# Layer norm at the end of a hybrid decoder layer, split by columns over DVE, TensorE and ScalarE

## The chip, the cores and the metric

The kernel runs on the 8 cores of one Trainium2 chip, all with the same program and without communication between them. The time is the device time of the slowest core in microseconds (us), as a median over runs. Engines: PE is TensorE (PEld its weight loads), DVE is VectorE, ACT is ScalarE, POOL is GpSimd, SP is the sync engine, which only issues DMAs.

## The reference

One decoder layer over x (1 x 1024 x 2048, float32) with a conditioning vector c (2048).

```python
mod = silu(c) @ w_ada + b_ada                      # 2048 -> 3 * 2048
shift, scale, gate = split(mod, 3)
u = x * (1 + scale) + shift
h = u @ w_in                                       # 2048 -> 8704 columns, in seven parts
y_pool = pool_mixer(p_in, w_pool_grp, pool_scale) * silu(p_gate)
y_attn = sliding_window_attention(q, k, v, sinks) * silu(a_gate)
merged = sigmoid(g_pool) * (y_pool @ w_pool_up) + sigmoid(g_attn) * (y_attn @ w_attn_up)
out = merged @ w_out                               # 2048 -> 2048
z = 2 ** 0.25 * x + gate * out
result = (z - mean(z)) * rsqrt(var(z) + 1e-5) * ln_g + ln_b      # over the 2048 columns
```

## The kernel before

Each core computes 128 of the 1024 rows (tokens), which lie on the 128 partitions, and reads all weights. The weights come as one stream of about 152 tiles of 128 x 2048 float32 (1 MB each), in the order of the list `STREAM`, into a ring of eight buffers (`raw`). SP issues them in order (L312 to L329), each as soon as the tile eight places earlier is used up.

Two kinds of tiles are in the stream. "mod" tiles hold rows of `w_ada`; DVE multiplies each by the broadcast silu(c) and sums along the row (`mod_column`, L529), which gives one column of shift, scale or gate. "w" tiles hold 2048 columns' worth of `w_in`, the up projections and `w_out`. In the first stage PE uses them directly in plain float32 (L828 to L840). From the second on each tile is split: ACT rounds it to the fast float32r format (`hi`, L388), DVE subtracts to get the rest (`lo`, L552), and PE adds three products (L773, L774, L778). The order on every engine is written out by hand: each engine has a loop over the tiles with a table `steps` that says after which tile a side job runs.

The end of the program, around the change:

- `ln_g` and `ln_b` come as columns. At the start PE spreads them to rows over all partitions (`spread`, L790, four 128x128 products for each 512 columns) and ACT copies the eight pieces to `g_row` and `b_row` (L400).
- z is made in pieces of 512 columns (the last two of 256): `gated` (L685), `residual` (L692) and `statistics` (L700) on DVE, each piece when its last weight tile has been used.
- The last tiles of the stream are columns of the gate (`last_mod_column`, L542, in two parts) and two halves of the last tile of `w_out` (`last_half`, L1038). PE spreads the last gate columns (L790), ACT copies them (L512), DVE makes the last two pieces of z.
- Layer norm: DVE aggregates the statistics (L739) and adds epsilon (L741), ACT takes the square root (L514), DVE takes the reciprocal (L751) and improves it with one Newton step of three small operations (L754, L758, L761). Two passes go over each of the four 512-column chunks: `scale(n)`, L746, is (z - mean) * g, and L766 is * rstd + b. The small steps lie between the four first passes, the four second passes follow in a row.
- SP stores each chunk (256 KB) when its second pass is done (L335).

```python
            scale(0)
            dve.wait_ge(std_made, 1)
            nc.vector.reciprocal(ln_c[:, 4:5], ln_c[:, 3:4]).then_inc(newton, 1)
            scale(1)
            ...
            for n in range(4):
                cols = slice(n * NB, (n + 1) * NB)
                dve.wait_ge(scaled, n + 1)
                nc.vector.scalar_tensor_tensor(z[:, cols], z[:, cols], ln_c[:, 6:7], b_row[:, cols],
                                               ALU.mult, ALU.add).then_inc(shifted, 1)
```

## Time and profile before

| | us |
|---|---|
| median of 2 runs | 493.27 (493.04 to 493.51) |
| profiled execution, its own time | 494.1 |
| span of its slowest core (core 3) | 492.4 |
| spans of all cores | 487.2 to 492.4 |
| busy: PE, DVE, ACT | 405.3, 334.0, 188.8 |

The profile is of one execution on its slowest core. Its span runs from the first to the last instruction of that core; the execution's own time has 1.7 us more around it. The rows from the trace stand further down.

### The profile page before, as it was taken

Reading aid. Unit: us, or ns where it says so; the run is one execution under the profiler, and the core shown is the slowest. Engines: PE = TensorE matmul, PEld = TensorE weight load, DVE = VectorE, ACT = ScalarE, POOL = GpSimd, SP = SyncE. Lnnn points to the kernel's source line nnn. Section 1 sums busy time; section 2 is a strip of 40 time slices with the busy share of each in tenths; the row PEclk is TensorE's granted clock in tenths of the full one; section 3 lists DMA queues with packets and bytes.
Section 4 is the critical chain, followed back from the end, with each engine's and each line's share of the span. In section 5 each row is a group of like instructions: output and inputs, shape, how many; then the busy total and the mean of one; then the engine's idle time right before and its main releaser. Section 6 shows DMA issues by size and latency. Waiting matters only on the chain.

```text
span 492.4 us, 4311 instructions; the slowest of 8 cores (487.2 to 492.4 us)
## 1 busy us (share of the span) xinstructions
PE 405.3 (82%) x1676; PEld 270.5 (55%) x1676; DVE 334.0 (68%) x321; ACT 188.8 (38%) x194; POOL 7.2 (1%) x26
## 2 busy tenths in 40 slices
PE   4868875877777659896989899997799989999970
PEld 5823322322232224664766678875688867767760
DVE  0456265444626641696988899888677999978977
ACT  2501000000000003563666665544777566766400
POOL 4100000000000000000000000000000000000000
PEclk9989898897989798999899999999799989999987
DMA  8899999999999999999999999999999999999952
GB/s 246 264 347 345 339 339 341 341 333 341 338 343 332 333 347 339 339 336 346 326 326 345 337 343 341 343 343 315 341 345 338 342 343 343 321 335 342 340 195 85
DMA packets 23203, 159.78 MB, mean 325 GB/s; under 512 B 2832, under 2 KB 2960, under 8 KB 4112
## 3 DMA queue, kind: packets, MB, share of 16 engines
q1 hardware_dynamic: 22608, 157.35, 94.1%
q10 hardware_dynamic: 576, 2.17, 1.3%
q8 instruction: 13, 0.21, 0.2%
q14 instruction: 6, 0.05, 0.0%
HBM read 158.46 MB, written 1.05 MB: 324 GB/s over the span
## 4 chain that ended last, share of the span: by engine, by line
DMA 46%; PE 31%; DVE 13%; ACT 5%; issue 3%; SPq 1%; DVEq 0%; ACTq 0%
DMA raw<-w_stream 46%; PE ps L778 6%; PE ps L828 6%; DVE lo L552 5%; PE ps L773 5%; PE ps L774 5%; ACT hi L388 4%; DVE raw L529 3%; PE ps L840 3%; ACT arena L449 1%; PE ps L1004 1%; PE ps L830 1%; DVE arena L602 1%; SPq L329 1%; PE ps L833 1%
## 5 line engine op out<-in xcount | busy, mean ns | idle before, releaser
L552 DVE TENSOR_TENSOR lo<-raw,hi 128x2048 fp32r<-128x2048 f32 x74 | 169.0, 2289 | 50.8 <-ACT hi L388 50.6
L388 ACT CAST hi<-raw 128x2048 fp32r<-128x2048 f32 x74 | 141.2, 1909 | 99.5 <-DMA raw<-w_stream 97.4
L529 DVE CUSTOM_DVE_ANT_0 raw<-raw,c,columns_sb 128x2048 f32<-128x2048 f32 x47 | 110.4, 2348 | 89.2 <-DMA raw<-w_stream 89.2
L828 PE MATMUL ps<-raw,x_in 128*128 128x512 f32 x128 | 77.3, 761 | 45.2 <-DMA raw<-w_stream 27.0
L773 PE MATMUL ps<-hi,u_own 128*128 128x512 f32 (+1 forms) x240 | 96.5, 405 | 12.1 <-ACT hi L388 11.7
L774 PE MATMUL ps<-hi,u_own 128*128 128x512 f32 (+1 forms) x240 | 93.1, 391 | 0.0
L828 PEld LDWEIGHTS ps<-raw,x_in 128*128 128x128 f32 x128 | 29.6, 242 | 86.9 <-DMA raw<-w_stream 52.8
L778 PE MATMUL ps<-lo,u_own 128*128 128x512 f32 (+1 forms) x240 | 66.1, 399 | 5.8 <-DVE lo L552 5.0
L773 PEld LDWEIGHTS ps<-hi,u_own 128*128 128x128 f32 x240 | 46.3, 193 | 26.6 <-ACT hi L388 9.4
L409 ACT CAST u_own<-x_in 128x128 fp32r<-128x128 f32 x16 | 4.8, 298 | 133.9 <-DVE x_in L569 133.9
L778 PEld LDWEIGHTS ps<-lo,u_own 128*128 128x128 f32 x240 | 42.7, 190 | 23.2 <-DVE lo L552 15.6
L774 PEld LDWEIGHTS ps<-hi,u_own 128*128 128x128 f32 x240 | 46.2, 193 | 8.7 <-issue 0.2
L840 PE MATMUL ps<-raw,x_in 128*128 128x512 f32 x64 | 28.5, 599 | 0.0
L773 PE MATMUL ps<-hi,y_t 128*128 128x512 f32 x64 | 25.9, 405 | 1.8 <-ACT hi L388 1.8
L774 PE MATMUL ps<-hi,y_t 128*128 128x512 f32 x64 | 25.7, 401 | 0.0
L840 PEld LDWEIGHTS ps<-raw,x_in 128*128 128x128 f32 x64 | 11.8, 190 | 15.0 <-issue 15.0
L778 PE MATMUL ps<-lo,y_t 128*128 128x512 f32 x64 | 18.0, 404 | 0.1
L830 PE MATMUL ps<-raw,x_in 128*128 128x512 f32 x32 | 16.3, 592 | 0.0
L773 PEld LDWEIGHTS ps<-hi,y_t 128*128 128x128 f32 x64 | 12.3, 192 | 4.8 <-ACT hi L388 2.3
L778 PEld LDWEIGHTS ps<-lo,y_t 128*128 128x128 f32 x64 | 12.3, 197 | 3.5 <-DVE lo L552 0.7
L774 PEld LDWEIGHTS ps<-hi,y_t 128*128 128x128 f32 x64 | 12.3, 192 | 2.5
L790 PE MATMUL ps<-ident,c_act 128*128 128x128 f32 x32 | 6.5, 395 | 6.2 <-DVE c_act L519 6.2
(110 smaller groups left out, 258.2 us busy)
## 6 DMA issues: line engine op xcount, KB each, us to landing
raw<-w_stream SPq DMA_DIRECT2D x146, 1024.0 KB, 19.1
x_in<-xt ACTq DMA_DIRECT2D x2, 1024.0 KB, 10.0
raw<-w_stream SPq DMA_DIRECT2D x3, 512.0 KB, 18.0
arena<-w_grp SPq DMA_DIRECT2D x1, 1024.0 KB, 17.8
out<-z SPq DMA_DIRECT2D x4, 256.0 KB, 2.8
raw<-w_stream SPq DMA_DIRECT2D x2, 256.0 KB, 18.2
early<-consts ACTq DMA_DIRECT2D x1, 64.5 KB, 17.0
columns_sb<-cols SPq DMA_DIRECT2D x1, 52.0 KB, 4.7
```

The lines of the kernel that those rows point to most:

```text
L329: sp.dma_start(raw[:, n % RAW], w_stream[:, n]).then_inc(landed[n % RAW], 16)
L388: nc.scalar.copy(hi[:, m % HI], raw[:, slot(("w", m))]).then_inc(w_hi, 1)
L449: nc.scalar.activation(prob[:, kh % 2, j], prob[:, kh % 2, j], ACT.Exp, bias=negmax[:, h:h + 1], accum_out=den[:, h:h + 1])
L529: nc.vector.tensor_tensor_reduce(out=tile, in0=tile, in1=c2[:], scale=0.5, scalar=bias[:, n:n + 1], op0=ALU.mult, op1=ALU.add, accum_out=m ...
L552: nc.vector.tensor_tensor(lo[:, s], raw[:, s], hi[:, m % HI].bitcast(F32), ALU.subtract).then_inc(w_lo, 1)
L773: nc.tensor.matmul(bank, a_hi, w_hi_part, start=first, stop=False)
L774: nc.tensor.matmul(bank, a_lo, w_hi_part, start=False, stop=False)
L778: return nc.tensor.matmul(bank, a_hi, w_lo_part, start=False, stop=last)
L790: return nc.tensor.matmul(ps[:, bank, at * P:(at + 1) * P], column.broadcast_to([P, P]), ident[:], start=True, stop=True)
L828: nc.tensor.matmul(ps[:, bank], u_full[:, k, T:], raw[:, s, n * NB:(n + 1) * NB], start=k == 0, stop=k == NK - 1)
L830: nc.tensor.matmul(ps[:, 1], u_full[:, k, 0:T], raw[:, s, 0:NB], start=k == 0, stop=k == NK - 1)
L840: ins = nc.tensor.matmul(ps[:, bank], u_full[:, KT * k + kk, T:], raw[:, s, kk * NB:(kk + 1) * NB], start=KT * k + kk == 0, stop=KT * k + ...
```

## The change

The four chunks of the layer norm are treated in two ways.

Chunks 0 and 3 keep their two passes on DVE: `scale` and `shift`.

Chunks 1 and 2 are written as rstd * (g * z - mean * g + std * b). DVE multiplies z by g ahead of the mean (`weighted`, L751 of the new file), chunk 1 after the last split of a weight tile, chunk 2 before the last modulation column. PE copies g * z into PSUM by a product with the identity (`open_sum`, plain float32). Mean and standard deviation are each written as a high part, rounded to float32r, and a low part, three columns for each (`ln_cols`, the high part twice). PE turns these six columns into six rows, ACT copies them to SBUF (`ln_lhs`), and PE adds to the same PSUM bank one float32r product of them with six rows made from -g and b (`ln_rows`, `close_sum`). ACT multiplies each of the two banks by rstd straight into z. SP stores chunks 0, 1 and 3; ACT issues the store of chunk 2.

The rows for g and b of the middle chunks come in as a new small input `ln_in` (6 x 1027), loaded by a DMA on ACT's queue at the start. ACT and DVE split them into parts between the modulation columns of the first stage. Only six pieces instead of eight are spread and copied at the start. The Newton step is written in another form, with all its small operations after the first pass on chunk 0.

```diff
-            for n in range(4):
-
-                sp.wait_ge(shifted, n + 1)
+            def store(n):
                 sp.dma_start(out[:, n * NB:(n + 1) * NB], z[:, n * NB:(n + 1) * NB]).then_inc(stored, 16)
+
+            sp.wait_ge(shifted, 1)
+            store(0)
+            sp.wait_ge(normed, 1)
+            store(1)
+            sp.wait_ge(shifted, 2)
+            store(3)
...
+            act.dma_start(rows_in, ln_in).then_inc(rows_landed, 16)
...
+                if k == 4:
+                    act.wait_ge(rows_landed, 16)
+                    nc.scalar.mul(rows_hi, rows_in[:, 0:2 * NB], row_sign).then_inc(rows_rounded, 1)
+                    act.wait_ge(rows_rounded, 1)
+                    nc.scalar.mul(rows_in[:, 0:2 * NB], rows_in[:, 0:2 * NB], row_low).then_inc(rows_signed, 1)
...
+            nc.scalar.activation(ln_cols[:, 3:6:2].bitcast(F32R), ln_c[:, 2:3].broadcast_to([P, 2]), ACT.Sqrt, scale=4.0
+                                 ).then_inc(std_made, 1)
+            act.wait_ge(ln_turned, 1)
+            nc.scalar.copy(ln_lhs[:], ps[0:6, 5, 0:P]).then_inc(lhs_copied, 1)
+            act.wait_ge(rstd_made, 1)
+            for j, n in enumerate(LN_SUM):
+                act.wait_ge(ln_summed, j + 1)
+                nc.scalar.mul(z[:, n * NB:(n + 1) * NB], ps[:, n], ln_c[:, 8:9]).then_inc(normed, 1)
+            act.wait_ge(normed, 2)
+            act.dma_start(out[:, 2 * NB:3 * NB], z[:, 2 * NB:3 * NB]).then_inc(stored, 16)
...
+                if k == 5:
+                    dve.wait_ge(rows_signed, 1)
+                    nc.vector.scalar_tensor_tensor(ln_rows[:], rows_hi.bitcast(F32), row_pick, rows_in[:, 0:2 * NB],
+                                                   ALU.mult, ALU.add).then_inc(rows_made, 1)
...
+            def weighted(n):
+
+                cols = OUT_COLS[n]
+                dve.wait_ge(ln_copied, 6)
+                dve.wait_ge(stats_made, cols.stop // HALF)
+                nc.vector.tensor_tensor(z[:, cols], z[:, cols], g_row[:, cols], ALU.mult).then_inc(z_scaled, 1)
...
+            steps.setdefault(AT_Z[1] + 3, []).append(lambda: weighted(1))
...
             mod_column(3 * NK - 2)
+            weighted(2)
             last_mod_column()
...
+            def open_sum(j):
+
+                n = LN_SUM[j]
+                pe.wait_ge(z_scaled, j + 1)
+                nc.tensor.matmul(ps[:, n], ident[:], z[:, n * NB:(n + 1) * NB], start=True, stop=False)
+
+            def close_sum(j):
+
+                pe.wait_ge(lhs_copied, 1)
+                pe.wait_ge(rows_made, 1)
+                nc.tensor.matmul(ps[:, LN_SUM[j]], ln_lhs[:], ln_rows[:, j * NB:(j + 1) * NB], start=False, stop=True
+                                 ).then_inc(ln_summed, 1)
+
             spread_last_gate(0)
             last_half(0)
             spread_last_gate(1)
             last_half(1)
+            open_sum(0)
+            open_sum(1)
+            pe.wait_ge(mean_lo, 1)
+            pe.wait_ge(std_lo, 1)
+            nc.tensor.transpose(ps[0:6, 5, 0:P], ln_cols[:], ident[:]).then_inc(ln_turned, 1)
+            close_sum(0)
+            close_sum(1)
```

How DVE's last instructions stand, from the epsilon step (before) and from the copy of the mean behind it (after). Before:

```order
L741 TENSOR_SCALAR ln_c<-ln_c 128x1
L746 SCALAR_TENSOR_TENSOR z<-z,ln_c,g_row 128x512
L751 RECIPROCAL ln_c<-ln_c 128x1
L746 SCALAR_TENSOR_TENSOR z<-z,ln_c,g_row 128x512
L754 SCALAR_TENSOR_TENSOR ln_c<-ln_c 128x1
L746 SCALAR_TENSOR_TENSOR z<-z,ln_c,g_row 128x512
L758 TENSOR_SCALAR ln_c<-ln_c 128x1
L746 SCALAR_TENSOR_TENSOR z<-z,ln_c,g_row 128x512
L761 TENSOR_TENSOR ln_c<-ln_c 128x1
L766 SCALAR_TENSOR_TENSOR z<-z,ln_c,b_row 128x512 x4
```

After (lines of the new file):

```order
L812 CAST ln_cols<-ln_c 128x2
L799 SCALAR_TENSOR_TENSOR z<-z,ln_c,g_row 128x512
L815 RECIPROCAL ln_c<-ln_c 128x1
L817 TENSOR_TENSOR ln_cols<-ln_c,ln_cols 128x1
L821 TENSOR_TENSOR ln_c<-ln_c 128x1
L824 SCALAR_TENSOR_TENSOR ln_cols<-ln_c,ln_cols 128x1
L826 TENSOR_TENSOR ln_c<-ln_c 128x1
L828 TENSOR_SCALAR ln_c<-ln_c 128x1
L830 TENSOR_TENSOR ln_c<-ln_c 128x1
L805 SCALAR_TENSOR_TENSOR z<-z,ln_c,b_row 128x512
L799 SCALAR_TENSOR_TENSOR z<-z,ln_c,g_row 128x512
L805 SCALAR_TENSOR_TENSOR z<-z,ln_c,b_row 128x512
```

Eight wide passes have become four, the small steps stand in a row behind the first of them, and the last pass follows directly the one whose result it takes.

ACT's last instructions, from the last splits of weight tiles on. `ps` is PSUM, `arena` holds the gate row. Before:

```order
L479 ACTIVATE arena<-ps 128x512
L480 ACTIVATE u_own<-ps 128x512
L388 CAST hi<-raw 128x2048 x9
L512 COPY arena<-ps 128x256 x2
L514 ACTIVATE ln_c<-ln_c 128x1
```

After:

```order
L416 CAST hi<-raw 128x2048 x9
L546 COPY arena<-ps 128x256 x2
L548 ACTIVATE ln_c<-ln_c 128x1
L551 ACTIVATE ln_cols<-ln_c 128x2
L554 CAST ln_lhs<-ps 6x128
L558 ACTIVATE z<-ps,ln_c 128x512 x2
L560 DMA out<-z 128x512
```

Behind the square root ACT now has four computing instructions and a store. PE, likewise, has five products behind the last halves of the weights (its list ended with L1038 before).

## Rows read from the trace of the kernel before

**Rows 1.** The page: span, chain that ended last by engine, one costly group.

```profile
span 492.4 us, 4311 instructions; the slowest of 8 cores (487.2 to 492.4 us)
...
DMA 46%; PE 31%; DVE 13%; ACT 5%; issue 3%; SPq 1%; DVEq 0%; ACTq 0%
...
L552 DVE TENSOR_TENSOR lo<-raw,hi 128x2048 fp32r<-128x2048 f32 x74 | 169.0, 2289 | 50.8 <-ACT hi L388 50.6
```

**Rows 2.** The list of cores: span and mean granted clock of TensorE.

```profile
core 3: 492.4 us, clock 0.935
```

**Rows 3.** Windows by stage, core 3: busy time by engine, PEclk, DMA share, GB/s.

```profile
24.60:60.00 35.40, 27.39 (x87) 11.20 (x86) 16.01 (x18) 2.55 (x6) 0.00 (x0) 0.86 1.00 344
60.00:460.00 400.00, 342.93 (x1379) 228.09 (x1378) 287.69 (x259) 171.41 (x166) 0.00 (x0) 0.94 0.99 338
```

**Rows 4.** Timeline of DVE, core 3, before the last tiles: start, us, instruction, wait.

```profile
472.00 2.35 DVE L529 CUSTOM_DVE_ANT_0 raw<-raw,c,columns_sb 128x2048 f32<-128x2048 f32 x1 [0.27 <-DMA raw<-w_stream]
...
476.14 1.28 DVE L542 CUSTOM_DVE_ANT_0 raw<-raw,c,columns_sb 128x1024 f32<-128x1024 f32 x1 [1.77 <-DMA raw<-w_stream]
```

**Rows 5.** Timeline of core 7 at the same place.

```profile
471.29 1.28 DVE L542 CUSTOM_DVE_ANT_0 raw<-raw,c,columns_sb 128x1024 f32<-128x1024 f32 x1 [0.76 <-DMA raw<-w_stream]
```

**Rows 6.** Timeline of core 3 from the aggregated statistics to the stores.

```profile
482.84 0.37 DVE L739 BATCH_NORM_AGGREGATE ln_c<-stats 128x2 f32<-128x48 f32 x1
483.24 0.15 DVE L741 TENSOR_SCALAR ln_c<-ln_c 128x1 f32<-128x1 f32 x1
483.31 0.74 DVE L746 SCALAR_TENSOR_TENSOR z<-z,ln_c,g_row 128x512 f32<-128x512 f32 x1
483.43 0.20 ACT L514 ACTIVATE ln_c<-ln_c 128x1 f32<-128x1 f32 x1 [2.71 <-DVE ln_c L741]
483.97 0.16 DVE L751 RECIPROCAL ln_c<-ln_c 128x1 f32<-128x1 f32 x1
...
484.70 0.21 DVE L754 SCALAR_TENSOR_TENSOR ln_c<-ln_c 128x1 f32<-128x1 f32 x1
...
486.21 0.15 DVE L761 TENSOR_TENSOR ln_c<-ln_c 128x1 f32<-128x1 f32 x1
486.40 2.74 DVE L766 SCALAR_TENSOR_TENSOR z<-z,ln_c,b_row 128x512 f32<-128x512 f32 x4
487.18 2.32 SPq L335 DMA_DIRECT2D out<-z  x4
```

**Rows 7.** Timeline of core 3: transposes and their copy, one float32r product, PE's last products.

```profile
22.26 0.42 PEld L785 LDWEIGHTS ps<-ident,x_in 128*128 128x128 f32 x4 [0.88 <-issue]
...
22.95 0.59 ACT L407 COPY z<-ps 128x512 f32<-128x512 f32 x1 [0.76 <-PE ps L785]
...
455.44 0.19 PEld L773 LDWEIGHTS ps<-hi,u_own 128*128 128x128 f32 x1
455.65 0.39 PE L773 MATMUL ps<-hi,u_own 128*128 128x512 f32 x1
...
480.15 1.03 PE L1038 MATMUL ps<-raw,arena 128*128 128x256 f32 x4
```

**Rows 8.** Windows behind PE's end, core 3 and then core 0 (PEclk is third from last).

```profile
486.00:487.00 1.00, 0.00 (x0) 0.00 (x0) 0.96 (x3) 0.00 (x0) 0.00 (x0) 0.61 0.00 0
...
478.00:479.00 1.00, 0.00 (x0) 0.00 (x0) 0.97 (x5) 0.20 (x1) 0.00 (x0) 0.62 0.00 0
```

**Rows 9.** Groups of ACT's instructions by form: count, busy us, mean ns.

```profile
L479 ACT ACTIVATE arena<-ps 128x512 f32<-128x512 f32 x2 | 1.2, 589 | 0.0
...
L512 ACT COPY arena<-ps 128x256 f32<-128x256 f32 x2 | 0.7, 372 | 15.0 <-PE ps L790 15.0
```

**Rows 10.** The stores of core 3: landing times, and windows (last: DMA share, GB/s).

```profile
DMA to landing us min/median/max: 2.5/2.8/2.9
...
488.50:489.00 0.50, 0.00 (x0) 0.00 (x0) 0.50 (x1) 0.00 (x0) 0.00 (x0) 0.50 1.03 381
...
491.00:491.50 0.50, 0.00 (x0) 0.00 (x0) 0.00 (x0) 0.00 (x0) 0.00 (x0) 0.50 0.26 90
```

More of the change, by code:

```diff
@@ L112, with hybrid_layer @@
 AT_Z = (68, 70)
-def hybrid_layer(nc, xt, cols_in, consts, sinks, w_stream, w_grp, out):
+def hybrid_layer(nc, xt, cols_in, consts, sinks, ln_in, w_stream, w_grp, out):
     with ExitStack() as ctx:
@@ L181, in hybrid_layer @@
         pooled_t = q_t
+        rows_in = arena[0:6, 0:2 * NB + 3]
+        rows_hi = arena[0:6, 4096:4096 + 2 * NB].bitcast(F32R)
+        row_sign, row_low, row_pick = (rows_in[:, 2 * NB + n:2 * NB + n + 1] for n in range(3))
         wg = arena[:, 8704:10752].rearrange("p (g c n) -> p g c n", g=4, c=2)
@@ L267, in hybrid_layer @@
         newton = sem("newton")
+        z_scaled = sem("z_scaled")
+        mean_hi = sem("mean_hi")
+        mean_lo = sem("mean_lo")
+        std_lo = sem("std_lo")
+        ln_turned = sem("ln_turned")
+        lhs_copied = sem("lhs_copied")
+        rstd_made = sem("rstd_made")
+        ln_summed = sem("ln_summed")
+        normed = sem("normed")
         scaled = sem("scaled")
@@ L397, in _ @@
                 nc.scalar.copy(pscale[:, n * NB:(n + 1) * NB], ps[:, 4 + n]).then_inc(pscale_made, 1)
-            for n in range(8):
+            for n in range(6):
+                row = g_row[:, n * NB:(n + 1) * NB] if n < 4 else b_row[:, (n - 4) * NB:(n - 3) * NB]
                 act.wait_ge(ln_spread, n + 1)
-                nc.scalar.copy((g_row, b_row)[n // 4][:, n % 4 * NB:(n % 4 + 1) * NB], ps[:, ln_bank(n)]
-                               ).then_inc(ln_copied, 1)
+                nc.scalar.copy(row, ps[:, ln_bank(n)]).then_inc(ln_copied, 1)
             for k in range(NK):
@@ L803, in _ @@
                 ins.then_inc(pscale_spread, 1)
[L804 to L807 removed]
+            for n in range(6):
+                if n >= 2:
                     pe.wait_ge(c2_made, n - 1)
+                col, at = (g_col, 4 * n) if n < 4 else (b_col, 4 * LN_DIRECT[n - 4])
                 for j in range(4):
[L810 removed]
+                    ins = spread(ln_bank(n), j, col[:, at + j:at + j + 1])
                 ins.then_inc(ln_spread, 1)
             pe.wait_ge(pscale_made, 2)
[L814 removed]
+            pe.wait_ge(ln_copied, 6)
             for m, (stage, chunk, k) in enumerate(WEIGHTS[:N1]):
```

70 lines of the change are left out of this document (42 added, 28 removed).

## The prediction

> **What bounds the kernel now.** I read the page first: the span is 492.4 us, and the chain that ended last is 46% DMA, which is all the weight stream [rows 1]. The list of cores says that the profile is of core 3, the one that sets the time [rows 2]. The windows by stage say where which limit holds: from 24.6 to 460 us the 16 DMA engines are 99 to 100% busy at 338 to 344 GB/s [rows 3]. No compute saved there is worth anything. What follows the last landing is a serial end, and the change works in it: the layer norm after the last statistics. There the timeline shows DVE without a gap [rows 6]: the aggregate at 482.84, four passes of (z - mean) * g with the small steps of the Newton iteration in between, four passes of * rstd + b from 486.40 to 489.14, and a store behind each of these. The first store is issued at 487.18, the last at about 489.2 (the group of four ends at 489.50, each issue is some 0.34 long). The last question is what bounds from the first store to the end: the windows over the stores show the DMA engines full from 488.0 to about 491.0 (six windows of 0.5 us at 85 to 110%, 103% in the one shown) and still at 26% in the half microsecond after [rows 10]. So the end is not "last pass plus a store's latency": the four 256 KB stores are themselves transfer-bound, at about 0.77 us each.
>
> That gives a rule for the end, with constants from this trace: first store of a dense group issued, +0.8 until its data moves (487.18 to about 488.0), +0.77 for each store, +1.3 from there to the end of the span. For before: 487.18 + 0.8 + 4 x 0.77 + 1.3 = 492.36, against 492.4.
>
> **The DVE part.** Pitches: a small operation with nothing to wait for costs 0.07 (483.24 to 483.31), a 512-column pass 0.66 to the next start and 0.74 to its own end, a small operation that the next one waits for 0.19 (486.21 to 486.40), a three-operand one 0.21 long [rows 6]. New order from the variance at 483.24: mean copied 483.31, pass on chunk 0 at 483.38, reciprocal 484.04 (its square root is done at 483.63), low half of the mean 484.11, first product 484.25, low half of the square root 484.44 to 484.65, three more small steps to 485.14, then the second pass on chunk 0 until 485.88, the first on chunk 3 from 485.80 to 486.54, and the second, which now waits for the one directly ahead, from 486.58 to 487.33. DVE is through 1.8 us sooner than 489.14: four passes fewer (4 x 0.66 to 0.74, about 2.8) against about 1.0 of small steps that no longer lie between passes.
>
> **The TensorE and ScalarE part.** The bottom of this path is the low half of the square root, 484.65. Then: transpose of six columns. The nearest row is four transposes, 22.26 (weight load) to 22.95 (the copy by ACT starts), 0.69 for four [rows 7]; for one I take 0.4. ACT copies 6x128 out of PSUM: 128x256 takes 0.37 and 128x512 0.59 [rows 9], so 0.26 by that slope, plus 0.04 for each handover. The closing product: weight load at 455.44, matmul of 512 columns from 455.65 for 0.39, so 0.60 at full clock [rows 7]. Then ACT multiplies 128x512 out of PSUM by a column: 0.59 [rows 9]. Sum: 484.65 + 0.04 + 0.4 + 0.26 + 0.04 + 0.60 + 0.04 = 486.03; first middle chunk done at 486.62, its store issued at 486.66; second done at about 487.2, its store issued by ACT at about 487.3 (chunk 3's by SP at 487.4).
>
> The unknown is TensorE's clock there. Before, PE ends at 481.18 [rows 7] and its granted clock falls to 1.2 GHz during 486 to 487; on core 0 PE ended at 476.0 and the clock fell during 478 to 479, 2 to 3 us later [rows 8]. After, the two opening products (identity times z, plain fp32) run behind the last weights, from 481.2 to about 482.9 at full clock, so PE pauses for 1.8 us and may find either clock. At half clock the transpose and the closing product take about 0.2 and 0.4 more. Bounds for the first middle store: 486.66 and 487.3. I take 486.9, nearer to the full clock, since on core 3 the clock held for 5 us of idling. The opening products themselves are covered: even at 1.2 GHz they would take twice 1.7 and end at 484.6, when the transpose is first wanted.
>
> **The end after.** Store 0 leaves at about 485.9 and is through at 487.5. The three others form the dense group: 486.9 + 0.8 + 3 x 0.77 + 1.3 = 491.3, with the bounds 491.1 and 491.7. Against 492.4 that is 1.1 less (0.7 to 1.3). What of DVE's 1.8 us is not in it goes into the queue of stores: three stores within 0.7 us need 2.3 us of transfer, and before they were spaced at about their own length.
>
> The Trainium skill, in DMA: Bandwidth & Descriptors, section Issuing engines are not separate DMA queues, says that starting DMAs on several engines saves only the starting engine's time, as they run on the same 16 engines. By that rule the store moved to ACT's queue gives no transfer time back, and the end stays at 491.3; the busy shares at the stores agree, though no row of before has two queues storing at once.
>
> **Edits away from the end.** Two multiplications by g are moved ahead of the last tile. The one on chunk 1 goes before the modulation column that ends at about 469.5, the one on chunk 2 before the last column's first part. Each is a 128x512 pass of 0.68 at most. They are covered by DVE's waits for the stream: 0.27 before 472.00 and 1.77 before 476.14 [rows 4], 2.04 against 1.36. Cost nothing on core 3; on core 7 the wait before the last column is 0.76 [rows 5] and 0.6 would show, but that core's span is the 487.2 of the page's range, 5 us shorter [rows 1]. Without cover they cost 1.36. At the start two row spreads and two copies fall away (ACT 2 x 0.59 us [rows 9]): the first weights wait for their landing, and the stream bounds everything, so nothing. ACT's two and DVE's one operation on six rows: at most 1.2 us each (twice ACT's 0.59; half of DVE's 2.29 for 2048 columns [rows 1]) in a stage in which both wait for the stream; the ring of eight 1 MB tiles covers them.
>
> The new input is 6 rows of 4,108 bytes, 24.6 KB, in the stream's time. At the 338 GB/s of [rows 3] that is 0.07 us if all engines share it. I take 0.1 with its completion.
>
> The Trainium skill, same page, section Why a DMA increments its semaphore by 16 and not by 1, says that a transfer is split over the largest count up to 16 that divides its outer dimension, here six engines. Then an engine carries one row, and at a sixteenth of 338 GB/s that is an estimated 0.19 us on six engines which every tile also needs. The sum would lose 0.2 in place of 0.1. No row of before can tell the two apart.
>
> **Sum.** 1.1 - 0.1 = 1.0 less. Against the profiled execution (494.1, of which 492.4 is span) that is 493.1; against the median of the runs, 493.27, it is **492.3**.
>
> **Rivals.** *The stores are not the bound.* If two queues or a shorter burst let them overlap, the end is the last issue, 487.4, plus the landing's 2.8 [rows 10] and the 0.35 from there to the span's end: 490.6, a gain of 1.8, less 0.1: **491.6**. For: the landing of a store grew only from 2.5 to 2.9. Against: engines at 100%.
>
> *The gain is drowned.* The time is of the slowest of eight cores, whose stream ends within 5 us of each other for reasons outside this change; another input shifts addresses and the order in which the cores are served. If the slowest core's last tile lands 1 us later, nothing is seen: **493.2**. For: the spans lie between 487.2 and 492.4 [rows 1]. Against: the runs of before lie within 0.5 us.
>
> *Slower: the moved multiplications come onto the path.* If the slowest core's last column lands without the wait of [rows 4], DVE reaches it up to 1.36 late and everything behind it shifts: 1.36 - 1.0 = 0.4 more, **493.7**. It decides against the change when the two waits together are under 0.4 us. They are 2.04 on core 3; 0.76 is the least that I found on any core, so this is unlikely.
>
> TensorE's chain at half clock in all of its parts (0.7 instead of 1.1, so 492.7) belongs to the forecast's own range.
>
> **How the numbers follow.** Forecast (492.0 to 492.7) 0.6; stores not the bound 0.12; drowned 0.2; slower 0.08. The range for 8 in 10 takes in the first two and most of the third: 491.4 to 493.5. A change of 1 us is 0.2% here; a gain or loss over 2% is 9.9 us, and about 2% is what such a measurement tells from no change. No case comes near it, so 0.98 for within 2%, and 0.01 for each side.
>
> **What would show it.** Right: DVE's last pass about 4.1 us after the variance step instead of 5.9; the opening products ending before the transpose; ACT's first product with rstd about 3.4 us after the variance; three stores within 0.7 us with the DMA engines full for about 2.3 us, and landings that grow from one to the next (2.5 to over 3 us). Wrong: a transpose or closing product of well over 0.6, an ACT table load in the end, a gap on DVE before its last pass, a first part of the last column that waits for DVE and not for its landing, or a stream that ends at another time than in [rows 4].

## The result and the profile after

The changed kernel takes 492.16 us (median of 18 runs, 491.1 to 496.1), the kernel before 493.35 us beside it (16 runs, 492.69 to 494.64). The ratio is 0.9974, 95% interval 0.9965 to 0.9984: 1.3 us less, with an interval of 0.8 to 1.7. The ratio leaves out two runs of the changed kernel (496.1 and 495.7) in which the clock of some cores was lower. In two later comparisons of the same two kernels, on two chips, it was 0.9977 (0.9966 to 0.9989) and 0.9965 (0.9951 to 0.9978). The profiled execution took 492.65 us with a span of 490.9, where before it was 494.1 with 492.4.

The page of the changed kernel (core 5) has the same shape as [rows 1]: the stream leads, one instruction form of DVE costs what it did, and the stores are now three on SP's queue and one on ACT's. Their lines end with the median from issue to landing, in us.

```profile
span 490.9 us, 4308 instructions; the slowest of 8 cores (485.3 to 490.9 us)
...
DMA 52%; PE 23%; DVE 14%; ACT 6%; issue 4%; SPq 0%; DVEq 0%; ACTq 0%
...
L598 DVE TENSOR_TENSOR lo<-raw,hi 128x2048 fp32r<-128x2048 f32 x74 | 169.1, 2289 | 52.4 <-ACT hi L416 52.2
...
out<-z SPq DMA_DIRECT2D x3, 256.0 KB, 2.7
...
out<-z ACTq DMA_DIRECT2D x1, 256.0 KB, 3.5
```

The end of the kernel, core 5, answers to [rows 6]. The variance step is the row at 482.67, where before it was 483.24. Columns: start, us, instruction, wait.

```profile
482.67 0.15 DVE L811 TENSOR_SCALAR ln_c<-ln_c 128x1 f32<-128x1 f32 x1
...
483.85 0.22 DVE L824 SCALAR_TENSOR_TENSOR ln_cols<-ln_c,ln_cols 128x1 f32<-128x1 f32 x1
484.21 0.27 PE L1129 MATMUL ps<-ident,ln_cols 128*6 128x128 f32 x1 [1.82 <-DVE ln_cols L824]
484.52 0.26 ACT L554 CAST ln_lhs<-ps 6x128 fp32r<-6x128 f32 x1 [1.37 <-PE ps L1129]
...
484.83 1.21 PE L1118 MATMUL ps<-ln_rows,ln_lhs 6*128 6x512 f32 x2 [0.34 <-ACT ln_lhs L554]
...
485.33 1.91 SPq L355 DMA_DIRECT2D out<-z  x3
485.71 1.27 ACT L558 ACTIVATE z<-ps,ln_c 128x512 f32<-128x512 f32 x2 [0.94 <-PE ps L1118]
486.00 0.75 DVE L805 SCALAR_TENSOR_TENSOR z<-z,ln_c,b_row 128x512 f32<-128x512 f32 x1
487.01 0.37 ACTq L560 DMA_DIRECT2D out<-z  x1
```

ACT's pair ends at 486.98, 4.3 us behind the variance step, and DVE's last pass at 4.08 (486.75), where before it ended at 5.9. The first store leaves at 2.66 (485.33), before at 3.94. The end of the span is 490.9 - 482.67 = 8.23 us behind the variance step, where core 3 had 9.16 before.

TensorE found the lower clock here. Windows of core 5 (length, busy of PE, PEld, DVE, ACT, POOL, then PEclk, DMA share, GB/s):

```profile
483.00:484.00 1.00, 0.00 (x0) 0.00 (x0) 0.96 (x6) 0.15 (x2) 0.00 (x0) 1.00 0.00 0
484.00:485.00 1.00, 0.44 (x2) 0.26 (x3) 0.90 (x5) 0.26 (x1) 0.00 (x0) 0.82 0.00 0
485.00:486.00 1.00, 1.00 (x2) 0.32 (x2) 0.97 (x2) 0.29 (x1) 0.00 (x0) 0.50 0.00 0
```

After an idle stretch of 1.8 us and the transpose, the granted clock went from 2.4 to 1.2 GHz (the 0.82 of the second window puts that at about 484.6, just ahead of the closing pair at 484.83), and the two closing products took 1.21 us. On core 0 it held at 2.4 GHz, and the same pair took 0.73:

```profile
481.00 0.73 PE L1118 MATMUL ps<-ln_rows,ln_lhs 6*128 6x512 f32 x2 [0.34 <-ACT ln_lhs L554]
481.51 1.78 SPq L355 DMA_DIRECT2D out<-z  x3
481.60 1.27 ACT L558 ACTIVATE z<-ps,ln_c 128x512 f32<-128x512 f32 x2 [0.65 <-PE ps L1118]
...
482.89 0.38 ACTq L560 DMA_DIRECT2D out<-z  x1
```

Its windows over the stores:

```profile
482.00:482.50 0.50, 0.00 (x0) 0.00 (x0) 0.47 (x2) 0.50 (x2) 0.00 (x0) 1.00 0.26 102
482.50:483.00 0.50, 0.00 (x0) 0.00 (x0) 0.43 (x1) 0.36 (x1) 0.00 (x0) 1.00 1.01 381
483.00:483.50 0.50, 0.00 (x0) 0.00 (x0) 0.00 (x0) 0.00 (x0) 0.00 (x0) 0.83 0.77 287
483.50:484.00 0.50, 0.00 (x0) 0.00 (x0) 0.00 (x0) 0.00 (x0) 0.00 (x0) 0.50 1.06 373
...
485.00:485.50 0.50, 0.00 (x0) 0.00 (x0) 0.00 (x0) 0.00 (x0) 0.00 (x0) 0.50 0.67 246
```

On core 0 the variance step is at 478.83 and the span 486.5: 7.67 us. The DMA engines are at 77% or more from 482.5 to 485.0; this is [rows 10] again, with the four stores packed almost back to back behind the first. By the shares of the first and last window their data moves from about 482.37 to 485.33. The stores of core 5, whose middle chunks come later, show a gap at 487.0 and are then full:

```profile
487.00:487.50 0.50, 0.00 (x0) 0.00 (x0) 0.00 (x0) 0.00 (x0) 0.00 (x0) 0.50 0.46 176
487.50:488.00 0.50, 0.00 (x0) 0.00 (x0) 0.00 (x0) 0.00 (x0) 0.00 (x0) 0.50 1.03 381
...
489.50:490.00 0.50, 0.00 (x0) 0.00 (x0) 0.00 (x0) 0.00 (x0) 0.00 (x0) 0.50 0.21 62
```

The eight cores side by side, all from the same profiled execution. "Half tile to variance" is from the first use of the last tile's first half to the variance step; "end" is from the variance step to the end of the core's own span.

```
core                        0     1     2     3     4     5     6     7
span                      486.5 489.3 490.5 485.3 487.0 490.9 486.4 490.3
half tile to variance      4.56  4.45  4.81  4.44  4.44  4.82  4.52  4.77
closing pair on TensorE    0.73  0.73  1.01  0.79  0.73  1.21  0.73  1.22
variance to end            7.67  7.70  7.86  7.63  7.60  8.23  7.66  8.24
```

Before, the two measures were 4.51 to 4.55 (4.94 on core 3, 6.17 on core 4) and 9.07 to 9.22 (9.69 on core 4). So the end is 1.5 us shorter at the full clock and 0.93 at the lower one. And a second thing stands in the table: the three slowest cores are the three with 4.77 or more in the row above it. Core 5 shows what happens there. It answers to [rows 4]:

```profile
475.71 0.69 DVE L751 TENSOR_TENSOR z<-z,g_row 128x512 f32<-128x512 f32 x1
476.32 1.28 DVE L588 CUSTOM_DVE_ANT_0 raw<-raw,c,columns_sb 128x1024 f32<-128x1024 f32 x1
477.75 1.28 DVE L588 CUSTOM_DVE_ANT_0 raw<-raw,c,mod_sum 128x1024 f32<-128x1024 f32 x1
...
479.10 0.52 PEld L857 LDWEIGHTS ps<-ident,mod 128*128 128x128 f32 x4 [0.52 <-DVE mod L588]
```

The moved multiplication by g stands directly ahead of the last modulation column. That column has no wait for the stream (core 3 had 1.77 before), so DVE reaches it late, and TensorE waits 0.52 for its result.

The 4.94 of core 3 before has another cause: TensorE's clock. Its four products with the first half tile took 1.57 there (the row at 478.30), where the same four take 1.13 on core 5 now, and the windows show 1.2 GHz from 476 to 479. These 0.44 make up the difference to 4.51:

```profile
478.30 1.57 PE L1038 MATMUL ps<-raw,arena 128*128 128x256 f32 x4
...
475.00:476.00 1.00, 1.00 (x5) 0.90 (x6) 0.00 (x0) 0.00 (x0) 0.00 (x0) 0.99 0.29 115
478.00:479.00 1.00, 1.00 (x5) 0.91 (x4) 0.87 (x2) 0.37 (x1) 0.00 (x0) 0.50 0.02 6
```

The span's difference of 1.5 us between the two profiles is then, by its parts: 0.93 from the end, 0.12 from the stretch ahead of it (4.94 less 4.82), and 0.45 from a last tile whose first half is used at 477.85 and not at 478.30. The last part belongs to these two executions and not to the change. The 0.12 is a balance of two: about 0.43 that the lower clock had cost core 3 before, less about 0.3 that the moved multiplication costs core 5 now.

### The profile page after: what moved, and what is told of

Read it like the earlier page. It is cut to its first block, busy times and chain, and to the rows that moved or that the text cites. A ratio compares the mean times of both kernels' runs of the same rounds, so it can differ in the third digit from the quotient of the medians.

```text
span 490.9 us, 4308 instructions; the slowest of 8 cores (485.3 to 490.9 us)
## 1 busy us (share of the span) xinstructions
PE 406.9 (83%) x1667; PEld 266.2 (54%) x1667; DVE 334.6 (68%) x324; ACT 191.4 (39%) x198; POOL 7.2 (1%) x26
## 4 chain that ended last, share of the span: by engine, by line
DMA 52%; PE 23%; DVE 14%; ACT 6%; issue 4%; SPq 0%; DVEq 0%; ACTq 0%
DMA raw<-w_stream 52%; DVE lo L598 6%; PE ps L894 5%; PE ps L845 4%; ACT hi L416 4%; DVE raw L575 4%; PE ps L840 4%; PE ps L841 3%; PE ps L906 3%; DVE arena L652 1%; ACT arena L483 1%; PE ps L896 1%; PE ps L975 1%; PE ps L899 1%; DVE raw L588 1%
## 5 line engine op out<-in xcount | busy, mean ns | idle before, releaser
L894 PE MATMUL ps<-raw,x_in 128*128 128x512 f32 x128 | 79.1, 775 | 44.7 <-DMA raw<-w_stream 34.1
L906 PE MATMUL ps<-raw,x_in 128*128 128x512 f32 x64 | 28.5, 599 | 0.0
L840 PE MATMUL ps<-hi,y_t 128*128 128x512 f32 x64 | 25.6, 400 | 2.6 <-ACT hi L416 2.6
L841 PE MATMUL ps<-hi,y_t 128*128 128x512 f32 x64 | 25.0, 390 | 0.0
L896 PE MATMUL ps<-raw,x_in 128*128 128x512 f32 x32 | 16.3, 592 | 0.0
L845 PEld LDWEIGHTS ps<-lo,y_t 128*128 128x128 f32 x64 | 11.3, 188 | 5.9 <-DVE lo L598 3.8
L483 ACT ACTIVATE arena<-arena,small 128x256 f32<-128x256 f32 x16 | 7.9, 498 | 10.4 <-DVE small L660 10.4
```

What stands on the lines that cost most here:

```text
L483: nc.scalar.activation(prob[:, kh % 2, j], prob[:, kh % 2, j], ACT.Exp, bias=negmax[:, h:h + 1], accum_out=den[:, h:h + 1])
L840: nc.tensor.matmul(bank, a_hi, w_hi_part, start=first, stop=False)
L841: nc.tensor.matmul(bank, a_lo, w_hi_part, start=False, stop=False)
L845: return nc.tensor.matmul(bank, a_hi, w_lo_part, start=False, stop=last)
L894: nc.tensor.matmul(ps[:, bank], u_full[:, k, T:], raw[:, s, n * NB:(n + 1) * NB], start=k == 0, stop=k == NK - 1)
L896: nc.tensor.matmul(ps[:, 1], u_full[:, k, 0:T], raw[:, s, 0:NB], start=k == 0, stop=k == NK - 1)
```

## The experiments

Twelve kernels ran, some of them the same kernel again, in three groups; each group had its own runs of the kernel before on the same chip (medians 491.61, 491.62 and 493.1). Ratios are always against those.

### The multiplications by g taken away

```diff
-                nc.vector.tensor_tensor(z[:, cols], z[:, cols], g_row[:, cols], ALU.mult).then_inc(z_scaled, 1)
+                nc.vector.tensor_copy(spare[:, n:n + 1], ident[:, n:n + 1]).then_inc(z_scaled, 1)
```

> The changed kernel without the two early passes z * g on DVE (a one-column copy stands in their place, so the middle chunks lack their factor g). Measured: time from the start of the product with the first half of the last weight tile (it starts at its landing) to the variance step, core by core. The changed kernel has 4.44 to 4.56 us on five cores and 4.77, 4.81 and 4.82 on cores 7, 2 and 5, which are the slowest three and the ones on which DVE comes to the last column without a wait. If the two passes are partly on the path there (theory), every core shows 4.4 to 4.5, DVE waits for the landing before both parts of the last column, and the time falls by about 0.3 us. If the passes are covered everywhere, as the prediction had it for the slowest core (rival), and the longer stretch on those three cores comes from the stream, some cores still show about 4.8 and the time stays. The time from the variance to the end stays at 7.6 to 7.7 or 8.2 in both.

Measured: 490.16 us (10 runs), ratio 0.9964 (0.9942 to 0.9987). From the half tile to the variance it is 4.44 to 4.49 on all eight cores, and the last column waits for the stream on all eight, 0.28 to 1.51. Core 3 of this kernel at the place of the fence above:

```profile
472.50 0.15 DVE L752 COPY spare<-ident 128x1 f32<-128x1 f32 x1
...
473.25 1.28 DVE L589 CUSTOM_DVE_ANT_0 raw<-raw,c,columns_sb 128x1024 f32<-128x1024 f32 x1 [0.60 <-DMA raw<-w_stream]
```

The moved passes are what makes 4.8 out of 4.45 on some cores: their price is up to 0.37 us where the wait is missing, and 0.1 or nothing elsewhere. The theory held in the stretch. In the time of the whole kernel it isn't resolved: the changed kernel's three ratios (0.9965 to 0.9977) lie inside this one's interval. The other half of the expectation missed: the end was to be 7.6 to 7.7 or 8.2, and it was 7.72 to 9.61. What lengthens it appeared in several of the next kernels too, and is taken up below (pairs of cores).

### TensorE's pause filled

```diff
             open_sum(1)
+            for _ in range(2):
+                nc.tensor.matmul(ps[:, 0, 0:384], ident[:], z[:, NB:NB + 384], start=True, stop=True)
             pe.wait_ge(mean_lo, 1)
```

> The changed kernel with two more float32 products of 384 columns behind the opening products, into a PSUM bank that nobody reads, so that TensorE has about 1.3 us more work in its pause of 1.8 us before the transpose. If the pause is what brings TensorE to the lower clock in the closing products (theory), all cores show the closing pair in 0.73 us, and variance to end is 7.6 to 7.7 us on all eight, where cores 5 and 7 of the changed kernel had 1.21 and 8.2; the time falls by up to 0.5 us when the slowest core is such a one. If the clock falls for what happened earlier (rival), some cores still show 1.0 to 1.2 us for the pair and 7.9 to 8.2 us to the end. If the extra products are in the transpose's way, it starts later than 1.55 us after the variance step.

> The changed kernel with the two extra products in TensorE's pause, again, against the changed kernel on the same chip. Theory: closing pair 0.73 us on all eight cores once more, and no core at 8.2 us whose partner is far away; the time at most 0.3 us below the changed kernel's, since the slowest core is only sometimes one with a low clock. Rival: the median of the time does not move (within 0.2 us), since what is won there is hidden by the pair's shared transfer.

It ran twice. The first time: 490.2 us (10 runs), ratio 0.9989 (0.9966 to 1.0012). The second time: 490.96 us (6 runs), 0.9959 (0.9944 to 0.9973), with the changed kernel at 0.9965 (0.9951 to 0.9978) beside it. The closing pair takes 0.72 to 0.73 on all 16 cores of the two profiles. Core 4 of the second:

```profile
479.50 1.45 PE L1128 MATMUL ps<-z,ident 128*128 128x384 f32 x4
...
482.11 0.72 PE L1118 MATMUL ps<-ln_rows,ln_lhs 6*128 6x512 f32 x2 [0.34 <-ACT ln_lhs L554]
```

The ends, expected at 7.6 to 7.7, are 7.62 to 9.56 and 7.78 to 9.57 (pairs of cores again). The reading of the 1.21 as a matter of the clock held: with work in the pause the clock stays at 2.4 GHz. In three profiles of the changed kernel 9 of 24 cores have a closing pair of more than 0.74 (0.79 to 1.22). The kernels of four other experiments have the same unfilled pause, and 6 of their 32 cores do (3, 2, 1 and 0 of 8 in the kernels without the multiplications, with half stores, with the store moved and with GpSimd): 15 of 56 in all. Whether the kernel gets faster is not resolved: 0.6 us in the medians of the third group, with intervals that overlap.

### The opening products left out

```diff
-                nc.tensor.matmul(ps[:, n], ident[:], z[:, n * NB:(n + 1) * NB], start=True, stop=False)
...
-                nc.tensor.matmul(ps[:, LN_SUM[j]], ln_lhs[:], ln_rows[:, j * NB:(j + 1) * NB], start=False, stop=True
+                nc.tensor.matmul(ps[:, LN_SUM[j]], ln_lhs[:], ln_rows[:, j * NB:(j + 1) * NB], start=True, stop=True
```

> The changed kernel without the two opening products (so the middle chunks lack their term g * z, and TensorE pauses for 3.5 us and more before the transpose in place of 1.8). If the pause sets the clock (theory), the closing pair takes 1.0 to 1.2 us on more cores than the three of eight of the changed kernel's first profile, most of them, with 8.0 to 8.2 us to the end; the transpose may stretch too. If it doesn't (rival), the share of such cores stays at a third or less.

Measured: 494.98 us in a single run, in which cores 0 and 1 had a mean clock of 0.84 and spans of 493, so its time says little. On these two the clock stood at 0.81 even ahead of the pause. With the longer pause (3.5 instead of 1.8 us) six of the eight cores have a closing pair of 1.21 or 1.22; core 4 has 0.80 and core 2 0.73. The ends are 8.28 to 10.49, where 8.0 to 8.2 was expected. On five of the six the transpose is caught too, 0.37 for 0.27. Core 5:

```profile
480.76 0.37 PE L1127 MATMUL ps<-ident,ln_cols 128*6 128x128 f32 x1 [3.54 <-DVE ln_cols L824]
...
481.48 1.22 PE L1116 MATMUL ps<-ln_rows,ln_lhs 6*128 6x512 f32 x2 [0.34 <-ACT ln_lhs L554]
```

So the opening products, which do half of the sum, are also what keeps the clock up for the closing ones on most cores: above 0.74 are 7 of 8 without them (5 of 6 without cores 0 and 1), 9 of 24 with them (15 of 56 with the other kernels), none of 24 with more work in the pause (the kernel with both edits, below, among them).

### Stores of half the size

```diff
-                sp.dma_start(out[:, n * NB:(n + 1) * NB], z[:, n * NB:(n + 1) * NB]).then_inc(stored, 16)
+                sp.dma_start(out[:, n * NB:n * NB + HALF], z[:, n * NB:n * NB + HALF]).then_inc(stored, 16)
```

(and the same for ACT's store)

> The changed kernel with only the first 256 of each chunk's 512 columns stored (the other half of the output is left out). If the dense group of stores is bound by its transfer, at about 0.77 us each (theory), a store is 0.39 us and the end comes 1.0 us sooner on cores at the full clock: 6.6 to 6.7 us from the variance step to the end in place of 7.6 to 7.7. If the end is the last issue plus a fixed landing (rival), it stays at 7.5 to 7.7.

Measured: 488.34 us in a single run, against 491.61 for the kernel before. The computation ahead of the stores is as it was (first store 2.67 behind the variance step, DVE's last pass 4.09), but the end comes at 6.70, 6.75 and 6.76 on cores 5, 4 and 1, where the changed kernel has 7.60 to 7.70 (the other cores have 6.89 to 7.32; see pairs of cores). Core 5, whose span is 483.7 (the last line is the group of SP's three stores):

```profile
479.67 1.78 SPq L355 DMA_DIRECT2D out<-z  x3
481.06 0.37 ACTq L560 DMA_DIRECT2D out<-z  x1
```

Its four stores, from issue to landing:

```profile
DMA to landing us min/median/max: 1.9/2.0/2.2
```

The end is bound by the bytes of the stores, which is the base of the prediction's rule; the rival *the stores are not the bound* fell. At half the size it seems to be the other way round: the last two stores are issued at about 4.1 and land 2.0 to 2.2 later, and with the 0.35 that the prediction counted from a landing to the span's end that gives 6.4 to 6.6 of the 6.7. Here it is a store's latency that sets the end.

### Chunk 2's store on SP's queue

```diff
             store(3)
+            sp.wait_ge(normed, 2)
+            store(2)
...
-            act.wait_ge(normed, 2)
-            act.dma_start(out[:, 2 * NB:3 * NB], z[:, 2 * NB:3 * NB]).then_inc(stored, 16)
```

> The changed kernel with chunk 2's store issued by SP, behind chunk 3's, in place of ACT. If the transfers bound the group (theory), the end stays within 0.1 us of 7.6 to 7.7 us behind the variance step, since the last issue moves only from 4.05 to about 4.5 us, while the engines are still at the second store. If the second queue brings overlap (rival), the end comes 0.3 to 0.4 us later.

Measured: 490.19 us in a single run. The ends are 8.28 to 8.80 on three pairs of cores whose variance steps are 1.0 to 1.3 apart, and 9.00 and 9.09 on one where they are 0.1 apart. The changed kernel has 8.14 to 8.81 at 0.7 to 1.4 and 9.08 to 9.76 below 0.4 (the list at the end). This is inconclusive: no cost of the order of issue can be seen beside that effect.

### The multiplications on GpSimd, and both edits

```diff
+            for n in LN_SUM:
+                cols = OUT_COLS[n]
+                pool.wait_ge(stats_made, cols.stop // HALF)
+                nc.gpsimd.tensor_tensor(z[:, cols], z[:, cols], g_row[:, cols], ALU.mult).then_inc(z_scaled, 1)
```

(and `weighted` taken out of DVE's program; the second kernel fills TensorE's pause as well)

> The changed kernel with the two early passes z * g on GpSimd, which is idle there, instead of DVE; nothing is left out. If those passes cost 0.3 us on the slow cores (theory), the stretch from the half tile's landing to the variance step is 4.4 to 4.5 us on every core, DVE waits for the landing of the last column's first part on every core, and the time is about 0.3 us below the changed kernel's. If GpSimd's passes slow DVE's down (rival), DVE's 2048-column sum beside them takes more than 2.35 us, and the stretch stays long or grows; if GpSimd takes over 5 us for the pass on chunk 2, the opening product waits for it and the transpose comes later than 1.55 us after the variance.

> The changed kernel with both: z * g on GpSimd and two more products in TensorE's pause. Theory: 4.4 to 4.5 us to the variance step and the closing pair in 0.73 us on all eight cores, so 7.6 to 7.7 us to the end where no other core stores at the same time; the time 0.3 to 0.8 us below the changed kernel's. Rival: the clock falls in spite of the extra products on some core (closing pair 1.0 to 1.2 us), as it did on three of eight cores of the changed kernel; or the stores of cores that end together take back what was won, and the time is the changed kernel's within 0.2 us.

> The changed kernel again, as the partner of the two that follow on this chip. Ratio to the kernel before about 0.9974, as in its first comparison (0.9965 to 0.9984). From the landing of the half weight tile to the variance step 4.44 us where DVE waits for the last column, up to 4.8 where it doesn't.

Measured side by side: the changed kernel 490.49 us (11 runs), ratio 0.9977 (0.9966 to 0.9989); with the multiplications on GpSimd 490.89 (12 runs), 0.9987 (0.9976 to 0.9999); with both edits 490.73 (12 runs), 0.9987 (0.9970 to 1.0003). These intervals don't tell the three apart. The stretch from the half tile to the variance did not fall to 4.45 everywhere but rose: 4.43 to 5.28 on seven cores and 6.30 on core 4 with the first, 4.34 to 5.20 with both. The 6.30 is not GpSimd's alone: that core's TensorE was at 1.2 GHz there (first line below), as core 4 was in the profile of before, with its 6.17. The 5.28 of core 2 is the measure for GpSimd. Core 4 of the first, and behind the dots its core 7:

```profile
477.00:478.00 1.00, 1.00 (x4) 0.82 (x3) 0.14 (x1) 0.37 (x1) 0.00 (x0) 0.50 0.00 0
...
469.82 2.33 DVE L580 CUSTOM_DVE_ANT_0 raw<-raw,c,columns_sb 128x2048 f32<-128x2048 f32 x1
469.99 3.29 POOL L404 TENSOR_TENSOR z<-z,g_row 128x512 f32<-128x512 f32 x1 [6.69 <-DVE stats L755]
472.48 1.88 DVE L593 CUSTOM_DVE_ANT_0 raw<-raw,c,columns_sb 128x1024 f32<-128x1024 f32 x1 [0.32 <-DMA raw<-w_stream]
...
469.26 1.26 POOL L404 TENSOR_TENSOR z<-z,g_row 128x512 f32<-128x512 f32 x1 [6.68 <-DVE stats L755]
```

GpSimd's pass takes 1.26 when DVE has nothing to do and 3.29 when it comes in beside a DVE pass of 2.33; then the DVE pass after it takes 1.88 instead of 1.28. A split of 2048 columns took 3.37 instead of 2.29. The Trainium skill, in SBUF — State Buffer, section Who interferes with whom, says that DVE and GpSimd share one port pair, locked by one of them at a time, and that a DVE instruction with two inputs in SBUF contends with a GpSimd instruction that reads SBUF. The numbers agree: 1.26 and the 2.16 for which the DVE pass still ran make 3.42, against 3.29. Of the two theories the rival held. With both edits the closing pair is 0.72 to 0.73 on all eight cores, but so it is, this once, with the multiplications on GpSimd alone; and the other gap is open.

### The old passes in a better order

```
changed:     four passes on DVE (chunks 0 and 3), chunks 1 and 2 on TensorE and ACT
this kernel: the before kernel's eight passes on DVE, with the small steps behind the
             first, then scale and shift chunk by chunk, each with its store behind it
```

> The kernel before with its eight passes in another order: the small steps right behind the first pass on chunk 0, then the second pass on chunk 0, and for each further chunk its first and second pass together, each store behind. The work on DVE is the same, the first store leaves at about 2.3 us behind the variance step in place of 3.94. If the gain of the change is the passes taken off DVE (theory), the last pass ends at about 6.5 us and the end is at about 9.3, no better than the 9.07 to 9.22 of before. If it is the earlier first store alone that moves the end (rival), the end comes at 2.3 + 0.8 + 4 x 0.77 + 1.3 = 7.5 us.

Measured: 492.5 us in a single run, against 493.1. The first store leaves at 2.34, sooner than in either kernel, and the end comes at 9.49 to 10.68. Core 2, with the variance step first:

```profile
480.11 0.15 DVE L741 TENSOR_SCALAR ln_c<-ln_c 128x1 f32<-128x1 f32 x1
...
482.45 4.68 SPq L335 DMA_DIRECT2D out<-z  x4
...
486.02 0.75 DVE L765 SCALAR_TENSOR_TENSOR z<-z,ln_c,b_row 128x512 f32<-128x512 f32 x1
```

The four stores now stand 1.4 apart, and the last leaves at 6.7; a store takes 2.4 to 2.7 to its landing on this core, up to 3.6 on others. An earlier first store is worth nothing as long as DVE has eight passes to make: the gain of the change is the passes that left DVE.

### The kernels before and after, again

> The kernel before, profiled beside the three that follow, for the end of its cores. In its first profile seven of eight cores took 9.07 to 9.22 us from the variance step to the end, and their variance steps lay 5.2 us apart. The four experiments ran on a chip on which these steps lie within 2 to 3 us of each other, and there many cores took up to 2 us longer from the variance to the end, with stores landing after up to 5 us. If that comes from several cores storing at once (theory), cores of the kernel before that end together show it too: over 9.5 us and landings over 3 us. If it comes from the changed kernel's denser group of stores alone (rival), the kernel before shows 9.1 to 9.2 us everywhere.

> The changed kernel a third time, as the partner on this chip of the kernel with the filled pause. Ratio to the kernel before 0.9974 and 0.9977 in its first two comparisons, so 0.9965 to 0.9989. The excess of the end over 7.7 us should again be there only on pairs of cores (0 and 1, 2 and 3, 4 and 5, 6 and 7) whose variance steps lie less than about 2 us apart, apart from 0.3 to 0.6 us where TensorE's clock is low.

The kernel before, in a single run: 492.23 us. The changed kernel in the third group: 491.57 (7 runs), ratio 0.9965 (0.9951 to 0.9978). The profile of the kernel before shows ends of 9.06 and 9.13 us behind the variance step on cores 6 and 7, and of 9.94 to 10.86 on the six others, with DVE's last pass at 5.89 or 5.90 and the first store at 3.93 or 3.94 on all eight. The difference is in the transfer. Core 5 of it (its neighbour core 4 is 0.9 us behind it), windows:

```profile
484.50:485.00 0.50, 0.00 (x0) 0.00 (x0) 0.03 (x1) 0.00 (x0) 0.00 (x0) 0.50 1.24 205
485.00:485.50 0.50, 0.00 (x0) 0.00 (x0) 0.00 (x0) 0.00 (x0) 0.00 (x0) 0.50 1.26 123
```

Core 6, whose neighbour core 7 was through 3.8 us earlier:

```profile
485.00:485.50 0.50, 0.00 (x0) 0.00 (x0) 0.50 (x2) 0.00 (x0) 0.00 (x0) 0.50 1.05 385
485.50:486.00 0.50, 0.00 (x0) 0.00 (x0) 0.23 (x1) 0.00 (x0) 0.00 (x0) 0.50 1.10 352
```

Engines that show as full move 385 and 352 GB/s on core 6 here (275 to 385 over its five full windows), and 205 and 123 on core 5. A store of core 6 lands 2.5 to 2.8 us after its issue, one of core 5 2.9 to 4.5.

## Why the prediction came out

It said 492.3 against 493.27, 1.0 less; the measurement says 1.3 less (0.8 to 1.7). Its terms did not all hold, and those that missed have opposite signs, so that it comes this close (492.3 for a median of 492.16) is partly luck.

**The bound: held.** What is saved lies behind the last statistics, and there the stores' bytes bound the end. This is shown by the stores of half the size (6.7 for 7.65), and from the other side by the interleaved passes (an earlier first store with no gain).

**The DVE part: held.** Forecast behind the variance step: low half of the square root done at 1.41, store 0 at 2.66, start and end of the last pass at 3.34 and 4.09. Measured on core 5: 1.40 (the row at 483.85 and its 0.22), 2.66, 3.33 and 4.08. Every pitch from [rows 6] could be carried over. The opening products end 1.8 before the transpose is wanted, so they are covered, as forecast, and landings grow from 2.4 to 3.5.

**TensorE and ACT: at full clock the steps held; the upper bound for the lower clock was too high.** Forecast for the full clock: ACT's copy at 1.85, closing product at 2.15, ACT's first multiplication at 2.79. Measured on core 0: 1.85, 2.17, 2.77. For the lower clock the transpose and the closing product were to take 0.6 more together; the transpose kept the full clock (0.27, started at 1.54) and the multiplication started 0.27 late, at 3.04. So the first middle chunk is done at 3.04 + 0.60 = 3.64 on core 5, which is what the prediction had taken between its ends (the store at 486.9 is 3.66 behind 483.24), though by another way: the prediction leaned to the full clock, the core that set the time was at the lower one, and the clock cost half of the upper bound.

**The end: the rule held to 0.2.** At the full clock the middle chunks come so soon that all four stores run almost back to back: 2.67 + 0.8 + 4 x 0.77 + 1.3 = 7.85, and with three stores behind the first middle one (3.42) the rule gives 7.83. Measured is 7.60 to 7.70. On core 0 the four took 2.96 (482.37 to 485.33) and not 3.08, and the last term was 1.17 and not 1.3. At the lower clock there is the gap at 487.0, and three stores from 3.7 give 3.7 + 0.8 + 3 x 0.77 + 1.3 = 8.1 (measured 8.23). The forecast for the end was 8.06, with 7.8 to 8.5 as bounds: 0.2 short at the lower clock and 0.4 too long at the full one, where the measured end lies below the lower bound. What it did not have is the neighbour: with a second core storing at the same time the end is 8.1 to 9.8, above its upper bound on 8 of the 12 cores that this happened to.

**"Cost nothing" for the moved multiplications: missed.** The cover was counted as two waits on one core, 2.04 us against 1.36. On the three slowest cores of the profile the wait ahead of the last column was gone, and the passes cost 0.32 to 0.37 (4.77 to 4.82 against 4.45), which the kernel without them doesn't pay on any core. In the changed kernel's three profiles that is so on 5 cores of 24. The missing wait is not enough for it: cores 0, 4 and 6 have none either, and lose 0.1 or nothing. What decides is which of two paths is the longer. In the changed kernel the variance step comes at least 4.44 behind the first use of the half tile, and at least 4.92 behind DVE's start on the second part of the last column. On core 5 DVE started 0.10 ahead of the half tile (477.75 and 477.85), so DVE's path counts and the stretch is 4.82; on core 4 it started 0.50 ahead (474.46 and 474.96), and the stretch is 4.44. The same two numbers give the stretch within 0.03 on all 24 cores, as well as the 4.91 and 4.68 on two cores of the kernel with half stores. DVE can thus be up to 0.48 late for nothing, and what it is later than that costs in full. The comparison of the two profiled spans hides this price, as core 3 had lost 0.43 to the clock before. The mechanism was that of the rival *slower: the moved multiplications come onto the path*; its price was a fourth of the 1.36, as most of the two passes was covered even there. The step that failed is *cost nothing on core 3* with its cover of 2.04: it took the waits of one profiled execution as a property of the kernel, and they differ from core to core and from run to run. The profile of before could have told: the prediction calls the 0.76 of core 7 the least on any core, but the same wait is 0.59 on core 0 and 0.65 on core 6, whose span of 491.4 is only 1.0 short of the slowest. On core 6 the two waits are 0.45 and 0.65, 1.10 against 1.36:

```profile
472.90 2.35 DVE L529 CUSTOM_DVE_ANT_0 raw<-raw,c,columns_sb 128x2048 f32<-128x2048 f32 x1 [0.45 <-DMA raw<-w_stream]
475.90 1.28 DVE L542 CUSTOM_DVE_ANT_0 raw<-raw,c,columns_sb 128x1024 f32<-128x1024 f32 x1 [0.65 <-DMA raw<-w_stream]
```

**The rival *drowned*: not what happened, but near.** Three comparisons give 1.1 to 1.7 less. What the prediction held against it, runs of before within 0.5 us of each other, rested on two runs; the sixteen beside the changed kernel spread over 2.0. The last tile lands at times that vary as well: the two profiles alone differ by 0.45 on the slowest core.

**Left open.** The 0.1 us for the new input and the copies and rows at the start was not tested: the profile gives no landing for ln_in. The row operations took 1.14, 1.15 (ACT) and 1.27 us (DVE, forecast at most 1.2), in a stage in which the stream bounds. Which queue issues chunk 2's store, and whether a filled pause makes the whole kernel faster, would need more runs than their effects of some tenths of a microsecond allowed.

## What to carry to other kernels

At a kernel's end, count the stores as a queue with a rate, shared with the neighbouring core: engine time that is saved ahead of them is worth only what brings the dense group of stores forward. Work that is moved into "idle" time of an engine is covered only by the smallest wait found on all the cores that can end last, in several profiles, not by the waits of one. A short TensorE job after a pause should be costed at both clocks, or TensorE given something to do until then.

## What the runs showed of the hardware

**Two neighbouring cores share the bandwidth of their stores.** "Gap" is the difference of the two cores' variance steps, each from its own span's start; the ends are those of the two cores.

```
kernel before:   gap 3.07  3.22  4.27  3.77 -> ends 9.06 to 9.18
                 gap 1.53 -> 9.69 9.22    gap 1.93 -> 10.01 9.94
                 gap 0.90 -> 10.16 10.86  gap 0.13 -> 10.17 10.24
changed kernel:  gap 2.77 to 4.97 (six pairs) -> 7.60 to 7.86; at the lower clock 8.23 to 8.28
                 gap 0.78 -> 8.14 8.62    gap 0.80 -> 8.21 8.41
                 gap 0.69 -> 8.24 8.53    gap 1.42 -> 8.81 8.59
                 gap 0.38 -> 9.08 9.10    gap 0.01 -> 9.55 9.76
stores halved:   gap 0.38 -> 7.08 7.26    gap 0.07 -> 7.15 7.32 (others 6.70 to 6.89)
```

Cores 0 and 1, 2 and 3, 4 and 5, 6 and 7 are such pairs. When both store at once, an end takes up to 2 us longer, the rates fall as low as 205, 123 and 107 GB/s in three windows in a row with engines at a share of 1 or more (core 5 above), and landings of 2.5 us grow to as much as 5.3. With half the bytes the surplus is 0.4 to 0.6. So it is the bytes that the two write that count. No effect of any other core shows: in the eleven profiles with whole stores other than those of the interleaved kernel and the one without opening products, 28 cores have their partner more than 2.4 us away, and all of them end as in the first and fourth rows of the list, though for 12 of them some third core is within 0.3 us. This is read from many cores side by side; no kernel here moved one core of a pair alone. The starts of the spans of two cores may differ as well, so a gap is uncertain, and there are exceptions: the interleaved kernel has an end of 10.68 at a gap of 2.34 and 9.49 and 9.62 at 0.43, the second run with the filled pause 9.15 and 9.57 at 1.42, and the kernel with GpSimd only 8.44 and 8.15 at 0.19. The Trainium skill, in HBM Reference, section Specifications (TRN2), says that the two cores of a domain share its bandwidth, about 358 GB/s each when both stream. The stream agrees: core 3 read at 338 [rows 3] while its neighbour was streaming too. The stores don't: two cores that write at once get much less here, and the measurement decides. For this change it means that where a pair meets at the end, up to 2 us come on top, more than the 1.3 that it brings; the kernel before pays them as well (10.86 for 9.1).

**The clock at the end of a pause is not one value.** Behind the same 1.8 us without work for TensorE the closing pair took 0.72 to 0.73 on 15 cores of 24 and 0.79 to 1.22 on 9; the values between are pairs in which the clock changed (on core 2, with 1.01, it fell about 0.26 into the pair). Nor does the clock follow at once: on core 3 before, TensorE paused 2.66 us up to 474.92 and was back at work at 2.4 GHz for a microsecond, and from 476 to 479 it worked without a gap at 1.2 GHz.

**GpSimd and DVE exclude each other**: a pass of 1.26 takes 3.19 to 3.43 on the one, and one of 1.28 takes up to 2.18 on the other (1.88 on core 4). Work given to GpSimd while DVE reads two tiles of SBUF was not taken off DVE's time: the pass cost DVE 0.69 when it made it itself, and up to 0.9 of delay when GpSimd did.
